# Eight conditioning rows computed in the values' stage and spread by float32r products, and a one-time place for the fourth expert's gate matrix

**Profiler page.** How to read it: one execution, slowest core, us unless ns; L and a number is a source line. 1 busy time by engine, 2 the same in 40 slices (tenths; PEclk the granted TensorE clock), 3 DMA queues, 4 the chain that set the end, 5 groups by cost and what they waited for, 6 DMA issues and landing times.

```text
span 1555.3 us, 22931 instructions
## 1 busy us (share of the span) xinstructions
PE 1482.4 (95%) x9454; PEld 1027.3 (66%) x9454; DVE 708.1 (46%) x1292; ACT 573.0 (37%) x778; POOL 411.2 (26%) x314
## 2 busy tenths in 40 slices
PE   5999999999999899999999999799999899999998
PEld 3787888888767543444443443378888678878786
DVE  2469988575545831211212111326423634333674
ACT  2431424454343311222221221334445355364554
POOL 0000000010000100000000000259878785857564
PEclk9999999999999999999999999999999999999999
DMA  9732224326689999999999999656456343434432
GB/s 321 242 117 82 82 82 156 124 97 240 245 304 331 344 410 427 426 426 428 428 427 427 427 430 426 247 181 230 156 171 216 134 162 109 151 120 136 136 109 95
DMA packets 108738, 381.18 MB, mean 245 GB/s; under 512 B 7782, under 2 KB 9614, under 8 KB 94958
## 3 DMA queue, kind: packets, MB, share of 16 engines
q1 hardware_dynamic: 108654, 380.02, 64.8%
HBM read 378.95 MB, written 1.05 MB: 244 GB/s over the span
## 4 chain that ended last, share of the span: by engine, by line
PE 77%; DMA 10%; DVE 4%; ACT 3%; POOL 1%; issue 1%; SPq 0%; DVEq 0%; ACTq 0%; POOLq 0%
PE ps L812 12%; PE ps L813 12%; PE ps L821 12%; PE ps L1234 11%; DMA arena<-in_w_exp_up 9%; PE ps L1244 5%; PE ps L1005 3%; PE ps L1004 3%; PE ps L1011 3%; PE ps L1255 2%; PE ps L895 2%; PE ps L1265 1%; PE ps L1401 1%; POOL w_lo L2469 1%; DMA ring<-in_w_ret_out 1%
## 5 line engine op out<-in xcount | busy, mean ns | idle before, releaser
L2469 POOL TENSOR_TENSOR w_lo<-ring,w_hi 128x512 fp32r<-128x512 f32 x280 | 375.0, 1376 | 128.0 <-ACT w_hi L2550 116.3
L2550 ACT ACTIVATE w_hi<-ring 128x2048 fp32r<-128x2048 f32 x130 | 246.8, 1912 | 292.8 <-PE ps L821 130.2
L812 PE MATMUL ps<-w_hi,xt_hi 128*128 128x512 f32 x512 | 202.0, 395 | 0.0
L813 PE MATMUL ps<-w_hi,xt_lo 128*128 128x512 f32 x480 | 187.0, 390 | 0.0
L1538 DVE TENSOR_TENSOR w_lo<-ring,w_hi 128x2048 fp32r<-128x2048 f32 x60 | 138.0, 2302 | 68.9 <-ACT w_hi L2550 68.5
L1234 PE MATMUL ps<-arena 128*32 128x512 f32 x1408 | 155.3, 593 | 7.1 <-DMA arena<-in_w_exp_up 6.1
L812 PE MATMUL ps<-w_hi,yt_hi 128*128 128x512 f32 x352 | 138.6, 394 | 2.8 <-ACT w_hi L2550 2.4
L2469 POOL TENSOR_TENSOR w_lo<-ring,w_hi_ahead 128x512 fp32r<-128x512 f32 x8 | 9.9, 1270 | 475.0 <-ACT w_hi_ahead L2874 472.3
L821 PE MATMUL ps<-w_lo,xt_hi 128*128 128x512 f32 x512 | 126.7, 390 | 1.7 <-POOL w_lo L2469 1.7
L1234 PEld LDWEIGHTS ps<-arena 128*32 128x32 f32 x1408 | 48.5, 110 | 110.9 <-issue 109.7
L2132 DVE TENSOR_SCALAR selT<-ps 128x256 fp32r<-128x256 f32 x32 | 13.6, 425 | 232.5 <-ACT arena L2889 232.5
(11 more groups left out here) (327 smaller groups left out, 2348.3 us busy)
## 6 DMA issues: line engine op xcount, KB each, us to landing
arena<-in_w_exp_gate SPq DMA_DIRECT2D x22, 2048.0 KB, 24.1
arena<-in_w_exp_up SPq DMA_DIRECT2D x22, 2048.0 KB, 28.6
arena<-in_w_exp_down SPq DMA_DIRECT2D x21, 2048.0 KB, 27.8
ring<-in_w_in SPq DMA_DIRECT2D x40, 1024.0 KB, 5.1
ring<-in_b_w_in SPq DMA_DIRECT2D x40, 1024.0 KB, 5.1
ring<-in_a_w_in SPq DMA_DIRECT2D x24, 1024.0 KB, 5.2
ring<-in_w_exp_down SPq DMA_DIRECT2D x11, 2048.0 KB, 26.7
ring<-in_w_exp_gate SPq DMA_DIRECT2D x10, 2048.0 KB, 24.2
```

The costliest lines, as they stand in the source:

```text
L812: pe.matmul(o[:, tt, :], hi[:, k, x_], w[:, c, :], start=(bias is None and j == 0 and c == 0), stop=False)
L813: pe.matmul(o[:, tt, :], lo[:, k, x_], w[:, c, :], start=False, stop=False)
L2469: ins = pool.tensor_tensor(w_lo2[:, slots_of[n], k, :], ring[:, slots_of[n], k, :], w[:, k, :].bitcast(F32), ALU.subtract)
L2550: act.activation(part_of(n)[1][:, :, :], ring[:, slots_of[n]], ACT.Copy).then_inc(S("w_hi_full"), 1)
```

**Timings so far.**

- time, median of 3 runs: 1558.88 us (1558.36 to 1559.94)
- span of the profiled execution: 1555.3 us
- mean granted TensorE clock: 0.992
- TensorE busy: 1482.4 us (95%)
- VectorE, ScalarE, GpSimd busy: 708.1, 573.0, 411.2 us
- chain that ended last: 77% TensorE, 10% transfers
- moved by DMA: 381.18 MB, 245 GB/s in the mean

**Reference program.**

```python
mod_lat = s_lat @ p['w_ada'] + p['b_ada']                    # s_lat = silu(c), 1 x 1024; w_ada 1024 x 6144
sh_m, sc_m, gt_m, sh_f, sc_f, gt_f = jnp.split(mod_lat[:, None, :], 6, axis=-1)
...
u_lat = _modulate(h_lat, sh_m, sc_m)
q, k, v, g, glu, gates = _split_proj(u_lat @ p['w_in'] + p['b_in'])
...
mix = _merge_branches(o, g, glu, gates, p)                   # w_ret_out, w_conv_out, w_mix_out
h_lat = _layernorm(ALPHA * h_lat + gt_m * mix, p['ln1_g'], p['ln1_b'])
moe = _hier_moe(_modulate(h_lat, sh_f, sc_f), p)             # router, then for each of 32 experts:
...                                                          #   h = silu(t @ w_exp_gate[e]) * (t @ w_exp_up[e])
                                                             #   y += combine[:, e:e + 1] * (h @ w_exp_down[e])
h_lat = _layernorm(ALPHA * h_lat + gt_f * moe, p['ln2_g'], p['ln2_b'])
```

**Patch.** The sixteen tail units go from the output products to the values' stage, two behind each value unit. All eight tiles now gather in one PSUM tile: a sliding window of the latent vector (`s_window`) as the stationary operand puts tile t into row t of each quarter. VectorE adds the bias once and splits the sum into two float32r parts (`split_tail`), and a spread is one float32r product with a column of ones (`tail_hot`). The kernel asks for a DMA scratch of 256 bytes, and the arena begins below it; the space won holds these tiles, and later the gate matrix of expert 3 (`place_once`), loaded in the conv stage. In the router, matrix products on idle data (`stay_busy`) stand ahead of the first transposition, where tail units stood.

```diff
-ARENA = 53200 - RING * UC * W
-
-FLAG_AT = 16512
+SCRATCH = 256
+FLAG_AT = SCRATCH + 128
 RING_AT = FLAG_AT + 32
 ARENA_AT = RING_AT + 4 * RING * UC * W
+ARENA = (229344 - ARENA_AT) // 4
+PLACE = KC * W
...
-        for name in ("k", "v", "q", "g", "gate"):
+        w_ada = a["w_ada"][0]
+        stream("k", w_in, KCOLS, 2)
+        for t in range(4):
+            for j in range(2):
+                stream_unit("v", w_in, VCOLS[t], t, j)
+                for i in range(2):
+                    stream_unit("tail", w_ada, 4 + 2 * t + j, 2 * t + j, i)
+        for name in ("q", "g", "gate"):
             stream(name, w_in, IN_COLS[name], 2)
         for name, t, j in OUT_ORDER:
-            w = {"ret": "w_ret_out", "tail": "w_ada", "conv": "w_conv_out", "mix": "w_mix_out"}[name]
-            stream_unit(name, a[w][0], 4 + t if name == "tail" else t, t, j)
+            w = {"ret": "w_ret_out", "conv": "w_conv_out", "mix": "w_mix_out"}[name]
+            stream_unit(name, a[w][0], t, t, j)
...
+        tail_sum, _ = carve(W, on=o_ex)
+        tail_low, _ = carve(W, on=o_ex + W)
+        tail_lead = single_pass("tail_lead", W, on=o_ex + 2 * W)
+        tail_parts = single_pass("tail_parts", W, on=o_ex + 3 * W)
+        s_window, _ = carve(KC, 40, on=o_ex + 4 * W)
+        tail_cols, _ = carve(12, on=o_ex + 4 * W + 320)
+        tail_hot = single_pass("tail_hot", 8, on=o_ex + 4 * W + 336)
...
+        place_once, _ = carve(KC, W, on=o_ex)
...
-                if n == at_unit["tail", 4, 1]:
+                if n == at_unit["ret", 1, 1]:
 
                     sp.wait_ge(S("retT_turned"), 4)
                     expert_load(0, 0, UP)
-                if n == at_unit["tail", 6, 0]:
+                if n == at_unit["conv", 0, 1]:
+
+                    sp.wait_ge(S("mod_spread"), 8)
+                    sp.wait_ge(S("conv_done"), 2)
+                    sp.dma_start(place_once.rearrange("p k c -> p (k c)"), a["w_exp_gate"][0, 3:4].rearrange("e (p k) c -> p (e k c)", k=8)).then_inc(S("load_pick"), 16)
+                if n == n_before - 1:
 
                     sp.wait_ge(S("merged"), 2)
                     expert_load(2, 2, DOWN)
...
+                    sp.wait_ge(S("bias_cleared"), 2)
+                    for part in range(2):
+                        sp.dma_start(tail_sum[8 * part:8 * (part + 1)], a["b_ada"][0:1, 2 * D:6 * D].rearrange("o (r c) -> (o r) c", c=W)).then_inc(S("load_bias"), 16)
+                    sp.dma_start(tail_cols, a["c_tail"]).then_inc(S("load_bias"), 16)
...
             def first_experts():
 
+                sp.wait_ge(S("unit_done"), max(n for n in range(n_before) if slots_of[n] in (0, 1)) + 1)
+                expert_load(2, 2, GATE)
                 sp.wait_ge(S("unit_done"), end_of("mix", 1))
                 expert_load(0, 0, DOWN)
-                for part, slots in ((GATE, (0, 1)), (UP, (2, 3))):
-                    sp.wait_ge(S("unit_done"), max(n for n in range(n_before) if slots_of[n] in slots) + 1)
-                    expert_load(2, 2, part)
+                expert_load(2, 2, UP)
                 sp.wait_ge(S("h_ready"), NT)
                 sp.wait_ge(S("mod_spread"), 8)
...
+            def next_expert(e, j, rd, once=False):
 
                 done = (done_base(rd) if rd else n_before) - 6 * CLASSES
                 for part in (GATE, UP, DOWN):
                     sp.wait_ge(S("unit_done" + suffix(rd)), e * 6 + (done + 6 * j + (6 if part == DOWN else 4)))
-                    expert_load(e + j, class_of(j, rd), part)
+                    if once and part == GATE:
+                        sp.sem_inc(expert_full(class_of(j, rd), GATE), 16)
+                    else:
+                        expert_load(e + j, class_of(j, rd), part)
...
+                if rd == 0:
+                    for j in range(CLASSES):
+                        next_expert(CLASSES, j, rd, once=(j == 0))
+                with sp.Fori(CLASSES if rd else 2 * CLASSES, NE - 2, CLASSES) as e:
...
             def spread_tail(t):
 
-                pe.wait_ge(S("mod_rows"), 4 + t + 1)
-                o = buf(("tail", t))
-                pe.matmul(o[:, 1, :], hot[:, BIAS_ROWS["tail"] + t:BIAS_ROWS["tail"] + t + 1].broadcast_to([P, P]), bias_parts[:, :], start=True, stop=False)
-                pe.matmul(o[:, 1, :], pick[1][:, 0, :], mod_rows[1][:, t % 2, :], start=False, stop=True).then_inc(S("mod_spread"), 1)
+                pe.wait_ge(S("bias_ready"), 2)
+                o = claim(("tail", t))
+                pe.matmul(o[:, 1, :], tail_hot[:, t:t + 1].broadcast_to([P, P]), tail_parts[:, :], start=True, stop=True).then_inc(S("mod_spread"), 1)
...
-            both_tile("v", 0)
+            def tail_unit(t, j):
+                n = at_unit["tail", t, j]
+                if (t, j) == (0, 0):
+                    claim("tail_rows")
+                    pe.wait_ge(S("s_ready"), 2)
+                o = buf("tail_rows")
+                pe.wait_ge(S("w_full%d" % slots_of[n]), 16 * fills[n])
+                for c in range(UC):
+                    quarter = slice(32 * c, 32 * (c + 1))
+                    mm = pe.matmul(o[quarter, 0, :], s_window[:, UC * j + c, 7 - t:39 - t], ring[:, slots_of[n], c, :],
+                                   start=(t == 0 and j == 0), stop=(t == 7 and j == 1))
+                mm.then_inc(S("unit_done"), 1)
+
+            def value_tile(t):
+                for j in range(2):
+                    both_unit("v", t, j)
+                    for i in range(2):
+                        tail_unit(2 * t + j, i)
+
+            value_tile(0)
             turn_roped("k_roped", 1, ("kT", 1))
             for t in range(1, 4):
-                both_tile("v", t)
+                value_tile(t)
                 context_state(t - 1)
             in_tile("q", 0)
...
             ret_unit(0, 0)
-            pe.wait_ge(S("s_ready"), 2)
-            pe.wait_ge(S("load_pick"), 32)
-            tail_unit(0, 0)
+            spread_tail(0)
+            spread_tail(1)
             ret_unit(0, 1)
-            tail_unit(0, 1)
+            spread_tail(2)
...
             mix_unit(1, 1)
-            tail_unit(6, 0)
-            tail_unit(6, 1)
-            tail_unit(7, 0)
-            spread_tail(6)
...
             pe.wait_ge(S("load_router"), 64)
+            stay_busy(claim("router"), 56)
             turn_h(0)
             route(0)
-            tail_unit(7, 1)
             turn_h(1)
             route(1)
-            spread_tail(7)
...
+                if once:
+                    pe.wait_ge(S("load_pick"), 32)
                 for k in range(KC):
                     for i in range(2):
                         for q in range(2):
                             x_ = x_pair[:, k, SLOTS * odd + 32 * q:SLOTS * odd + 32 * (q + 1)]
-                            mm = pe.matmul(ps[SLOTS * i + 32 * q:SLOTS * i + 32 * (q + 1), 0, :], x_, places[m, GATE + i][:, k, :],
+                            w = place_once if once and i == 0 else places[m, GATE + i]
+                            mm = pe.matmul(ps[SLOTS * i + 32 * q:SLOTS * i + 32 * (q + 1), 0, :], x_, w[:, k, :],
...
+            dve.memset(tail_sum, 0.0).then_inc(S("bias_cleared"), 1)
+            link(dve.memset(s_window, 0.0))
+            settle()
+            link(dve.tensor_copy(s_window[:, :, 7:8], sT[:, 0:KC].unsqueeze(2)))
+            dve.tensor_copy(s_window[:, :, 15:16], sT[:, 0:KC].unsqueeze(2)).then_inc(S("s_ready"), 1)
...
+            def split_tail():
+                dve.wait_ge(S("load_bias"), 192)
+                dve.wait_ge(S("bias_cleared"), 2)
+                dve.wait_ge(S("unit_done"), end_of("tail", 7))
+                link(dve.tensor_copy(tail_hot[:, :], tail_cols[:, 0:8]))
+                dve.scalar_tensor_tensor(tail_sum, buf("tail_rows")[:, 0, :], tail_cols[:, 10:11], tail_sum, ALU.add, ALU.add).then_inc(S("pair_free%d" % plan["tail_rows"][0]), 1)
+                pair_evacuated(dve, "tail_rows")
+                link(dve.tensor_copy(tail_lead[:, :], tail_sum))
+                link(dve.tensor_scalar(tail_low, tail_sum, tail_cols[:, 9:10], None, ALU.mult))
+                settle()
+                dve.scalar_tensor_tensor(tail_parts[:, :], tail_lead[:, :].bitcast(F32), tail_cols[:, 8:9], tail_low, ALU.mult, ALU.add).then_inc(S("bias_ready"), 1)
+
+            split_tail()
...
-            product_rows("tail", 0, 4)
+            spread(0)
+            spread(1)
             lead("ret", 0, 3)
-            spread(0)
+            spread(2)
...
+def tail_columns():
+
+    out = np.zeros((P, 12), np.float32)
+    for q in range(4):
+        for part in range(2):
+            r = 32 * q + 8 * part + np.arange(8)
+            out[r, np.arange(8)] = 1
+            out[r, 8] = 1 - 2 * part
+            out[r, 9] = part
+    out[[4, 5, 12, 13], 10] = 1
+    return out
...
-    nc = bacc.Bacc("TRN2", target_bir_lowering=False, num_devices=1)
+    nc = bacc.Bacc("TRN2", target_bir_lowering=False, num_devices=1, dynamic_dma_scratch_size=SCRATCH)
```

(112 more changed lines are left out.)

**After the run.** Run time went up by 2.9%.

The changed kernel takes 1603.87 us (median; 1602.31 to 1604.72) beside 1558.63 us for the kernel before: a ratio of 1.0289 (95% interval 1.0269 to 1.031), 45 us slower.

| | before | after |
|---|---|---|
| span of the profiled execution | 1555.3 us | 1601.6 us |
| mean granted TensorE clock | 0.992 | 0.978 |
| TensorE busy | 1482.4 us (95%) | 1491.7 us (93%) |
| chain that ended last: TensorE, transfers | 77%, 10% | 79%, 7% |

The account below looks back on a forecast made before the run. TensorE was taken to bound the stretch, level with transfers in the expert stage until the last dozen experts, which wait for weights. Terms +3.5 - 5 - 2.4 - 3 - 6, about -13 us, gave 1546 us, range 1539 to 1555.

Parts of the forecast that it names:

- That the values' stage pays only for the products moved into it: Values' stage: sixteen conditioning products enter, with no TensorE idle time to hide them, +14.5 us.
- The strongest case for the other side: Four ring slots: eight value units each wait some 1.2 us (+10), expert stage gives nothing back (+6), ending near 1562 us.
- That nothing ahead of the values' stage changes: Stages ahead of the values' stage, such as the GLU stage: the sum had no term for them.
- The output products: Ahead of the mix's end: twelve conditioning products leave (-11 us), cheaper spreads (-5 us), waits for leading parts go (-2.4 us).
- The router: Router: the first product's time at a fallen clock and the conditioning product behind it mostly vanish, -3 us.
- The experts: Expert stage: one matrix fewer and earlier loads take about 6 us of the 8.6 us of waits for weights.

**Why the prediction was wrong.**

The forecast was 1546 us, 13 us faster; the kernel took 1603.87 us, 45 us slower. The main cause: at the end of each value tile TensorE must wait for ScalarE's copy of that tile out of PSUM, and the copy stands in ScalarE's program behind the rounding of a weight unit that comes late. With two conditioning loads behind every value unit in a ring of four slots, that unit's load goes out only when TensorE has ended the tile (177.13 us at the first border), and it took 9.68 us. TensorE waited 30.4 us in four such waits (11.7, 8.1, 8.1 and 2.6 us), and worked on at a granted clock of 0.83 to 0.92 in the windows from 180 to 270 us. The gathering of eight conditioning tiles in one PSUM tile adds to it, as it holds one of four PSUM pairs through the values' stage, so that a tile needs the copy half a tile earlier; its share of the 30.4 us is not shown, and by estimate up to 20 us (half a tile, 6 us of products, covered at each of three borders, and the last wait whole). With the copy put one place earlier in ScalarE's order and nothing else changed, the kernel took 1563.91 us, 40 us less. The second cause: the DMA queue waited 27.2 us for VectorE to clear a tile, with the weight loads of the GLU stage behind it; with the clearing alone moved to the start the kernel took 1590.78 us, 13 us less. With both orders mended it took 1552.93 us, 0.37% under the kernel before (interval 0.24% to 0.5%).

- **That the values' stage pays only for the products moved into it (failed; this is the step that turned the sign).** The forecast saw that TensorE never idles there, charged 14.5 us for sixteen products and put waits at nothing. With the orders mended, keys and values together take 14.6 us longer up to the last value product, with fourteen of the sixteen inside, so that price was close. As it was, they took 48.8 us longer, with 27.8 us of the waits up to there and the fallen clock behind each. The forecast counted work and not what the stage's buffers and orders allow: which load gets its slot when, and what stands in ScalarE's program ahead of the copy that frees a PSUM pair.
- **The strongest case for the other side** was a shortage of ring slots, with eight waits for rounded weights of 1.2 us, ending near 1562 us. It had the ring right and the place of the wait wrong: TensorE never waited for value weights, it waited for the copy behind their rounding. With three PSUM pairs in the values' stage of the kernel before, where the weights come in time, the same order of ScalarE cost 2.9 us. With the copy moved ahead, the pair still held and the units still late, ScalarE waited 91.8 us for transfers and TensorE in the values' stage not once for ScalarE. So the 30.4 us come from the late unit and the order together, and no sum of single prices has them.
- **That nothing ahead of the values' stage changes (failed).** The GLU stage was not in the sum. The new load of bias rows comes in the queue just ahead of the loads of weights. It waited for a clearing on VectorE, and the first product of the keys came 12.1 us later. With the clearing moved to the start it came at 90.9 us instead of 100.7, with both orders mended at 88.9, against 88.6 in the kernel before.
- **The output products (held in the sum).** Forecast were 18.4 us: 11 for the conditioning products that leave, 5 for the shorter spreads, 2.4 for waits. With the orders mended the stretch from the last value product to the end of the mix is 16.5 us shorter, and it contains 1.9 us of moved products: 18.4. The three terms were not measured apart, so that the sums agree to the tenth is in part luck.
- **The router (failed in size).** Forecast were 3 us; it gave 0.5. The 3.63 us at a fallen clock moved from the first router product to the second, since TensorE waits there for VectorE and ScalarE three times (1.11, 1.95 and 1.11 us), and the conditioning product that was taken out had stood in such a gap.
- **The experts (failed in size).** Forecast were 6 us from the waits for weights. These did fall, from 8.6 to 3.4 us, but the stage stayed at 450.3 us, since one wait of 4.7 us without a releaser came in. The fall itself goes with that wait: in the one profile with the extra place that lacks it, TensorE waited 7.0 us for weights, and the stage took 447.8 us. The matrix loaded ahead met a pause of 6.5 us in the transfers, which had no free place to load into. With both orders mended, the kernel took 1553.56 us without the extra place and 1553.73 with it, and the stage 448.9 and 449.8 us. So one matrix less gave nothing in the time; in the two profiles that lack the wait, the stage is 1.1 us shorter with the place (447.8 against 448.9).

The page "Perfetto Trace Analysis" of the Trainium skill (section "Optimization Strategy", under the identification of opportunities) says that the same gap repeating on the engine that should be saturated can mean that there isn't enough SBUF or PSUM for the next tile. The trace agrees in part: the four gaps of the values' stage are claims of a PSUM tile, but with as few pairs and the copy moved one place ahead they were gone, so here the order of the engine that empties the tile decided.

The page "TensorE: Matmul & The Clock Gate" of the Trainium skill (section "Architectural detail: the array is 16× 32×32, not 1× 128×128") states that ScalarE's queue is strictly first in, first out. The trace agrees: the copy of the first tile's latent half, whose products had ended at 169.7 us, was done at 189.7, behind the rounding that began at 186.89.

**What to carry to other kernels.**

A tile that accumulates over a whole stage is a buffer taken from it: list who claims the others in turn, which engine empties them, and what stands ahead of that copy in the engine's program. When loads are put between others in a short ring, ask which product frees the slot of each load and which engines work through the units in order, and keep copies that release a tile ahead of work that waits for a transfer; in the DMA queue, keep loads that wait for a compute engine away from those that feed the next stage. A transfer taken out of a stream gains only if the stream has a place to load the next one into at that time.

**What the runs showed of the hardware.**

A wait of TensorE of 4.5 to 5.0 us without a releaser appears once in the expert loop in four of the five profiles with the extra place (the changed kernel, the copy moved, and twice with both orders). It is not in the one with only the clearing moved, whose program on TensorE is the same as the changed kernel's, nor in the three profiles without the place. Where it appears, the waits for weights sum to 2.9 to 3.4 us; where it does not, to 7.0 us with the place and 7.6 to 9.8 without. With the place, the stage was 447.8 us without the wait and 449.8 to 450.3 with it. What it waits for was not tried and stays open.
